# A mixture-of-experts encoder on one core: expert weights read in two 4 KB pieces per partition, and the scatter matmuls over 128 rows instead of 64

## The edit

The two rows of a weight unit that a partition holds were neighbours in DRAM (rows 2p and 2p+1, 8 KB in one piece); they are now rows p and 128+p, two pieces of 4 KB. With them the order of the contraction changes, so the transposes of `xg` and `hidden` now read 128 neighbouring columns instead of every other one of 256. Apart from that, the scatter matrix is built twice as wide (a half that is zero outside partitions' own output half), transposed in four pieces instead of two, copied as 512 instead of 256 columns, and the four scatter matmuls contract over all 128 partitions instead of 64.

```diff
-C_IDENT, C_ALPHA, C_RANK, C_ONES, C_IOTA, C_EARLIER, C_WIDTH = 0, 128, 256, 384, 512, 640, 656
+C_IDENT, C_ALPHA, C_RANK, C_ONES, C_IOTA, C_EARLIER, C_WIDTH = 0, 128, 256, 384, 512, 832, 848
@@
     c[:, C_IOTA:C_IOTA + SLOTS] = slots
+    c[:, C_IOTA + SLOTS:C_IOTA + 5 * SLOTS] = -NONE
     c[:, C_IOTA + SLOTS:C_IOTA + 2 * SLOTS] = slots
+    c[:, C_IOTA + 4 * SLOTS:C_IOTA + 5 * SLOTS] = slots
@@
-        iota_twice = consts[:, C_IOTA:C_IOTA + 2 * SLOTS]
+        iota_halves = consts[:, C_IOTA + SLOTS:C_IOTA + 5 * SLOTS]
@@
-        scatT = arena[:, 1024:1280].rearrange("p (t n) -> p t n", t=NT)
-        scat = arena[:, 1536:1792].rearrange("p (t n) -> p t n", t=NT)
+        scatT = arena[:, 1024:1536].rearrange("p (t h n) -> p t h n", t=NT, h=2)
+        scat = arena[:, 1536:2048].rearrange("p (t h n) -> p t h n", t=NT, h=2)
@@
-            weights = [[A[w][layer].rearrange("e (u p k) n -> (e u) p (k n)", k=2, p=P)
+            weights = [[A[w][layer].rearrange("e (u k p) n -> (e u) p k n", k=2, p=P)
@@ load_turn
-                    sp.dma_start(ring[:, slot, :], src.rearrange("o p n -> (o p) n")).then_inc(landed[slot], 16)
+                    sp.dma_start(ring[:, slot, :].rearrange("p (k n) -> p k n", k=2),
+                                 src.rearrange("o p k n -> (o p) k n")).then_inc(landed[slot], 16)
@@
-            def of_pair_rows(src, j):
-
-                return src[:, 2 * P * (j // 2):2 * P * (j // 2 + 1)].rearrange("p (n k) -> p k n", k=2)[:, j % 2, :]
-
@@ transpose_gathered
-                    last = transpose(bank[7][:, P * j:P * (j + 1)], of_pair_rows(xg, j))
+                    last = transpose(bank[7][:, P * j:P * (j + 1)], xg[:, P * j:P * (j + 1)])
@@ expert
-                    last = transpose(bank[6][:, P * i:P * (i + 1)], of_pair_rows(hidden, i))
+                    last = transpose(bank[6][:, P * i:P * (i + 1)], hidden[:, P * i:P * (i + 1)])
@@
-                    last = transpose(bank[5][:, P * t:P * (t + 1)], scat[:, t, :])
+                    for h in range(2):
+                        at = (2 * t + h) * P
+                        last = transpose(bank[5][:, at:at + P], scat[:, t, h, :])
@@
-                        rows = slice(SLOTS * h, SLOTS * (h + 1))
-                        last = mm(acc[t][h][:, :], scatT[rows, t, :], y_sb[rows, :], start=False, stop=True, skip_group_check=True)
+                        last = mm(acc[t][h][:, :], scatT[:, t, h, :], y_sb, start=False, stop=True, skip_group_check=True)
@@ ScalarE
-                        copy(scatT.rearrange("p t n -> p (t n)"), bank[5][:, 0:NT * P]).then_inc(scatT_ready, 1)
+                        copy(scatT.rearrange("p t h n -> p (t h n)"), bank[5][:, :]).then_inc(scatT_ready, 1)
@@ VectorE
-                            last = v.tensor_scalar(scat[:, t, :], iota_twice,
+                            last = v.tensor_scalar(scat[:, t, :, :].rearrange("p h n -> p (h n)"), iota_halves,
                                                    rank_flat[:, t, bass.ds(k, 1)], gate_flat[:, t, bass.ds(k, 1)], ALU.is_equal, ALU.mult)
```

## What the kernel has to compute

```python
def grouped_moe(x, w_router, router_bias, w_gate, w_up, w_down):
    """Shared-router grouped MoE: best expert group, then top-2 experts inside it."""
    ...
    gates = jnp.sum(jax.nn.one_hot(idx, N_EXPERTS, dtype=jnp.float32) * w[..., None], axis=1)
    y = jnp.zeros((B * S, D), jnp.float32)
    for e in range(N_EXPERTS):
        h = jax.nn.silu(xt @ w_gate[e]) * (xt @ w_up[e])
        y = y + gates[:, e:e + 1] * (h @ w_down[e])
    return y.reshape(B, S, D).astype(x.dtype)
```

## Where the time went without the edit

| | |
|---|---|
| median of 3 runs | 1140.7 us (1136.22 to 1141.33) |
| profiled execution | 1136.22 us, span 1134.4 us |
| TensorE matmuls busy | 1044.8 us (92%) |
| TensorE weight loads busy | 457.3 us (40%) |
| VectorE busy | 259.8 us (23%) |
| ScalarE busy | 149.6 us (13%) |
| DMA moved | 430.57 MB, mean 380 GB/s |
| chain that ended last | PE 64%, DMA 25%, DVE 7% |

### One profiled run, no edit

The page is one execution under the profiler, slowest core; times in us unless marked ns, Lnnn a source line. Parts: engine busy times, 40 slices in busy tenths (PEclk is TensorE's granted clock), DMA queues, the critical chain, the costliest instruction groups (busy, mean ns, idle before and its releaser), DMA issues.

```text
span 1134.4 us, 13348 instructions
## 1 busy us (share of the span) xinstructions
PE 1044.8 (92%) x5134; PEld 457.3 (40%) x5134; DVE 259.8 (23%) x567; ACT 149.6 (13%) x262; POOL 11.4 (1%) x26
## 2 busy tenths in 40 slices
PE   6999989999999999999998789999999999999995
PEld 5998763333333333332232453333333333222331
DVE  2565853111111111111101641111111111111114
ACT  4645521000100010001001011001000100000001
POOL 1000000000000000000000000000000000000000
PEclk8999989999999999999999979999999999999998
DMA  9846594999999999999999998999999999999994
GB/s 289 274 148 233 214 387 157 373 422 421 422 421 421 422 423 422 421 422 422 421 421 418 415 380 338 410 422 422 421 422 422 421 422 422 422 422 422 422 421 180
DMA packets 74545, 430.57 MB, mean 380 GB/s; under 512 B 7997, under 2 KB 21613, under 8 KB 25362
## 3 DMA queue, kind: packets, MB, share of 16 engines
q1 hardware_dynamic: 72818, 424.32, 91.9%
q0 software_dynamic: 1696, 5.85, 1.5%
HBM read 429.08 MB, written 1.06 MB: 379 GB/s over the span
## 4 chain that ended last, share of the span: by engine, by line
PE 64%; DMA 25%; DVE 7%; issue 2%; ACT 1%; SPq 1%; DVEq 0%; POOL 0%; POOLq 0%
PE bank L831 42%; DMA ring<-w_up_dram 24%; PE bank L538 4%; PE bank L813 4%; PE bank L863 4%; PE bank L557 2%; PE bank L558 2%; PE bank L559 2%; DVE xT L1451 1%; PE bank L876 1%; DVE slot_r L1142 1%; SPq L432 1%; DMA ring<-w_in_dram 1%; DVE small L1331 1%; PE bank L552 1%
## 5 line engine op out<-in xcount | busy, mean ns | idle before, releaser
L831 PE MATMUL bank<-ring,arena 128*64 128x512 f32 x2048 | 454.9, 595 | 19.1 <-DMA ring<-w_up_dram 17.0
L831 PEld LDWEIGHTS bank<-ring,arena 128*64 128x64 f32 x2048 | 141.7, 137 | 327.3 <-issue 280.0
L831 PE MATMUL bank<-ring,xT 128*64 128x512 f32 x1024 | 226.8, 595 | 0.0
L1445 DVE TENSOR_TENSOR xT<-xT,bank 128x512 f32<-128x512 f32 x32 | 22.0, 688 | 503.2 <-PE bank L831 503.2
L831 PEld LDWEIGHTS bank<-ring,xT 128*64 128x64 f32 x1024 | 70.9, 137 | 133.1 <-issue 125.6
L863 PE MATMUL bank<-xT,arena 64*128 64x512 f32 x256 | 63.6, 615 | 28.7 <-DVE xT L1451 28.7
L939 ACT ACTIVATE arena<-bank 128x512 f32<-128x512 f32 (+2 forms) x67 | 32.9, 491 | 323.7 <-PE bank L813 287.3
L1103 ACT ACTIVATE xT<-bank 128x512 f32<-128x512 f32 x32 | 19.1, 597 | 395.2 <-PE bank L831 395.1
L1451 DVE COPY xT<-bank 128x512 f32<-128x512 f32 x32 | 22.1, 691 | 213.0 <-PE bank L831 213.0
L813 PE MATMUL bank<-x_sb,arena 128*64 128x512 f32 x272 | 64.2, 593 | 0.9 <-DVE arena L1398 0.9
L863 PEld LDWEIGHTS bank<-xT,arena 64*128 64x128 f32 x256 | 22.0, 186 | 72.0 <-DVE xT L1451 56.9
(11 more groups left out here) (187 smaller groups left out, 639.6 us busy)
## 6 DMA issues: line engine op xcount, KB each, us to landing
ring<-w_gate_dram SPq DMA_DIRECT2D x128, 1024.0 KB, 25.8
ring<-w_up_dram SPq DMA_DIRECT2D x128, 1024.0 KB, 25.9
ring<-w_down_dram SPq DMA_DIRECT2D x128, 1024.0 KB, 26.2
ring<-w_in_dram SPq DMA_DIRECT2D x12, 1024.0 KB, 10.7
ring<-w_out_mix_dram SPq DMA_DIRECT2D x4, 1024.0 KB, 4.8
ln_par<-ln_g_dram POOLq DMA_DIRECT2D x4, 512.0 KB, 6.6
ln_par<-ln_b_dram POOLq DMA_DIRECT2D x4, 512.0 KB, 7.3
x_sb<-x_dram SPq DMA_DIRECT2D x2, 512.0 KB, 4.0
```

The costliest lines, as they stand in the source:

```text
L831: last = mm(dst[SLOTS * h:SLOTS * (h + 1), :], lhs[:, k % 4, SLOTS * (k // 4):SLOTS * (k // 4 + 1)], ring[:, slot, D * kk + HALF * h:D * k ...
L1445: v.tensor_tensor(hidden, silu_g, bank[5][:, :], ALU.mult).then_inc(h_ready, 1)
```

## Timing with the edit

The edit cost 2.5% of the run time.

The changed kernel takes 1167.39 us (median; 1165.65 to 1168.86) beside 1139.77 us for the kernel before on the same chip: a ratio of 1.0249, 95% interval 1.0227 to 1.0271, about 28 us slower.

What follows compares the result with a forecast made beforehand. TensorE's work (27.16 us an expert) was taken to set most of a layer, the DMA (29.8) its end. +1.4 us an expert made +22 us a layer, less 8.7 of waits: +27 in all, 1168 us, between 1154 and 1185.

Steps and rivals of the forecast that it cites:

- The scatter: Four scatter matmuls of an expert on TensorE: full-array over 128 rows, about 3.5 us instead of 1.92, 1.6 more.
- The transposes: TensorE, each expert: eight plain transposes at 0.13 us instead of about 0.18 save 0.4 us; two added ones cost 0.25.
- The wider copies: Copies by ScalarE and VectorE: claimed to lie behind the down stream, off the path.
- TensorE's time for an expert: Whole expert on TensorE: net +1.4 us, from 27.16 to 28.6, still under the DMA's 29.8.
- The waits for weights that vanish: TensorE near each layer's end: 18 waits, 8.7 us, vanish since the lag per expert halves.
- The sum: All experts and layers: +22 us a layer over 16 experts, less 8.7 of waits: +14 a layer, +27 in all.
- The slower DMA: Weight loads: 4 KB pieces double the packets; if that costs the DMA 2 or 3%, the ring still covers it.
- The lag of TensorE's pace behind the DMA's: Each expert of the changed kernel: TensorE 28.6 us against the DMA's 29.8; the lag per expert halves.
- The claim that 5% would bind: Weight loads: if the 4 KB pieces cost the DMA 5%, it would bind again and add some 15 us more.
- The other way out: Scatter stays at 1.92 us, plain transposes save more than added ones cost: near 1138 us; chance of faster 0.03.

## Review

### Why the prediction was right in its time, and where its terms were wrong

**The cause of the slowdown.** The scatter, the four matmuls that add an expert's result to the layer's accumulators, lost the overlap of two row halves of the array. Four matmuls of 512 columns that ran two at a time over partitions 0 to 63 and 64 to 127 took 1.92 us; over 128 rows they run one after the other and take 3.63. A single record of these matmuls is nearly as long in both (median 589 and 592 ns), so what was lost is the overlap. With the wide scatter matrix kept, the old 8 KB loads, and the matmuls over 64 rows each, the kernel took 1139.44 us (ratio 1.0007); with the matmuls over 128 rows instead, on the same chip, 1172.22 us (1.029). The difference between these two is this one edit: 33 us, 1.72 us an expert (29.10 against 27.38), over 32 experts 55 us, less some 22 us of waiting for weights that a slower TensorE makes needless. The Trainium skill, "TensorEngine Tiling (Array Packing)", Overview, gives up to 2 times the speed for a contraction of at most 64 rows that is split into row tiles; the trace agrees, with 1.9 times.

**The scatter.** The prediction took four full-array matmuls at 3.5 us, from a pair seen elsewhere in the trace, so +1.6 us; measured +1.71. The mechanism was right, and the size within 0.1 us.

**The transposes.** The prediction expected 0.4 us an expert of saving from reading neighbouring columns and 0.25 of cost from two more pieces, so −0.15; measured is about +0.13. With the wider scatter matrix and its two added transposes alone an expert took 27.38 us against 27.16, a cost of 0.22; with the new loads and plain transposes alone it took 27.08, a gain of only 0.08. Two reasons show. The strided ones were priced with the tail of their group: four at 0.74 became four at 0.66, so 0.02 us apiece was to be had and not 0.05. And TensorE can't use the gain on the first four: the gathered tokens must come from ScalarE first. Timeline of ScalarE in the changed kernel:

```profile
227.13 0.60 ACT L939 ACTIVATE arena<-bank 128x512 f32<-128x512 f32 x1 [7.99 <-PE bank L812]
```

and of TensorE's weight loads at the same time:

```profile
227.01 0.42 PEld L541 LDWEIGHTS bank<-consts_sb,xT 128*128 128x128 f32 x4 [0.81 <-issue]
227.78 0.86 PEld L541 LDWEIGHTS bank<-consts_sb,arena 128*128 128x128 f32 x8 [0.35 <-ACT arena L939]
```

The copy ends at 227.73 and the next transpose loads at 227.78, after 0.35 us of idling. The first group's step was 0.77 before and is 0.76. The wider copies stayed off the path, as predicted: the kernel that had them and the added transposes, but the scatter over row halves, is the one of 1139.44 us. With scatter and transposes together, TensorE's time for an expert grew by 1.85 us, to 29.01, and not by 1.4, to 28.6.

**The waits for weights that vanish.** That they vanish was right; their size was not. The prediction took 8.7 us a layer, the sum in the list of waits. Timeline of TensorE in the kernel before, at the end of layer 0, two units of 1 MB that came late, and the last scatter:

```profile
611.56 1.94 PE L831 MATMUL bank<-ring,arena 128*64 128x512 f32 x8 [0.55 <-DMA ring<-w_up_dram]
614.04 1.94 PE L831 MATMUL bank<-ring,arena 128*64 128x512 f32 x8 [0.54 <-DMA ring<-w_up_dram]
627.28 1.99 PE L863 MATMUL bank<-xT,arena 64*128 64x512 f32 x8 [0.90 <-DVE xT L1451]
```

Such a late unit costs the difference between its step, 2.48 us from one start to the next, and the unhindered 1.72 (13.78 us for eight): 0.76 us. The list has 0.54 for it, since the matmuls of a unit that stands alone are busy for 1.94 us, 0.22 more than the step when the next unit's matmuls overlap their end. From first to last scatter (206.95 to 627.28), layer 0 was 12.9 us longer than 15 free steps. With only half of each unit's bytes loaded the kernel took 1111.47 us, 27 us under the kernel before, which is what waiting for weights cost it in all.

**The sum.** Predicted 32 x 1.4 = 45, less 17, about +27. By the traces: 32 x 1.85 = 59, less 27, +32; measured were 28 in the medians and 31 between the spans of the two traces. From first to last scatter layer 0 takes 435.1 us instead of 420.3, 14.8 more, where the prediction has 14 for the whole layer. Two errors, +14 and −10, nearly cancelled, and that 1168 us came so close to 1167.39 is in part luck.

**The slower DMA.** The prediction allowed 2 or 3% and said that the ring, the 19 weight buffers that are full when a layer's experts begin, would cover it. The rate went from 422 to 410 GB/s, 2.9% more time a byte, and TensorE waited for no weights: an expert needs 29.0 us of TensorE against 30.7 of the DMA, 1.7 x 16 = 27 us a layer, and the full ring hides about 29 (16 x 2.64 less the 13 that showed before; 32 with the new loads and plain transposes alone). The lag of TensorE's pace behind the DMA's that the prediction had at 1.2 us an expert (29.8 less 28.6) was thus 1.7. But this held only because the scatter had slowed TensorE too. With the 4 KB pieces and plain transposes alone, and the old scatter, the kernel took 1162.39 us, ratio 1.021 (1.0193 to 1.0227): 30.7 against 27.1, and 25.6 us of delay in layer 0. So the parts are not additive: +24 us for the loads alone, +34 for the scatter alone, +28 for both. Putting back the scatter alone gives back 5 of the 28 us (1162.39), and putting back the loads and strided transposes alone makes it a little worse (1172.22): the strided transposes account for about 3 us of that, 29.10 against 29.01 us an expert, and the rest lies outside the experts and stays open. The claim that 5% would bind was not tried.

**The other way out.** That the row halves might not overlap, which would have left the kernel near 1138 us, is refuted by the 3.63 against 1.92 us.

What stays open is why the DMA is 2.9% slower: whether it is the size of the pieces or their new addresses (rows p and 128+p) was not separated. The Trainium skill, "DMA: Bandwidth & Descriptors", Why small descriptors are slow, has a fixed cost of about 3 cycles a packet of 32-byte beats; worked out from it, two of 4 KB would take 262 cycles where one of 8 KB takes 259, an estimate of 1.2% for the size alone. The trace has 2.9% for size and addresses together.

### What to carry to other kernels

When two resources run level, take each one's free pace from a stretch where it waits for nothing, multiply by the steps, and subtract what the buffer hides; the parts of a change then do not add, and taking one part back can hide what it costs: here it gave at most 5 of 28 us, while each part alone cost 24 or 34. Price a late buffer by the start-to-start step against the free step and not by the idle time in the list of waits. A contraction of 64 rows in pairs over both row halves is worth keeping: padded with zeros to 128 rows it took 3.63 us here instead of 1.92.

### What was not expected of the hardware

Issue-to-landing time fell while the DMA got slower. In the page, DMA issues (KB each, median us to landing), before and after:

```profile
ring<-w_up_dram SPq DMA_DIRECT2D x128, 1024.0 KB, 25.9
```

```profile
ring<-w_up_dram SPq DMA_DIRECT2D x128, 1024.0 KB, 18.3
```

A TensorE that keeps the queue short is not the reason: with the new loads and plain transposes alone, where TensorE waits for the DMA, the median is 18.4 us too, and in 300 to 400 and in 500 to 600 us alike none took over 19.4. At 2.56 us a unit that is an estimate of 7 units in flight; with 8 KB pieces the median rose to 27 us late in a layer, by 2.48 us a unit about 11. What holds the number down is open. The DMA engines were busy throughout either way (a share of 1.01 and 1.03 in 500 to 600 us), so a landing time can't be read as how far the kernel runs ahead.
